# Multi-head attention of two layers written out pair by pair, the next pair's products set between the transposes of this one

### What does this kernel compute?

```python
q = jnp.einsum('blr,rhd->blhd', rmsnorm(cq, q_norm_g), w_uq)         # rank 384, 16 heads of 64 + 32
q_pe = apply_rope(q_pe, cos, sin)
k_nope, v = mla_expand(ckv, w_uk, w_uv)                              # rank 256, 16 heads of 64
sc = jnp.einsum('bqhd,bkhd->bhqk', qn, k_nope) + jnp.einsum('bqhr,bkr->bhqk', qp, k_pe)
p = jax.nn.softmax(sc.astype(F32) * MLA_SCALE, axis=-1)
o = jnp.einsum('bhqk,bkhd->bqhd', p, v)
return (o * jax.nn.silu(z)) @ w_out, ckv, kpe
```

### What was edited?

- The loop over pairs is written out: PE, DVE, ACT, POOL and SP have each pair's instructions one behind the other, with no trips.
- Before the loop come query, key and value of pair 0. Inside, the query, key and value products of pair j + 1 stand between the twelve transposes of pair j: six query steps behind transposes 0 to 5, two key steps behind 6 and 7, three value steps behind 8 to 10. The last pair's transposes stand alone.
- ACT's and DVE's share of that (taking query, key, value out of PSUM; the rotation) is put between their copies of transposed tiles.
- The value has two buffers, `v_h[0]` and `v_h[1]`, in the part of `xT` that is free during attention. PSUM double banks rotate by pair in layer 3 and stay in layer 0.
- adaLN: the rows have a buffer of their own, the products come behind the attention product, and `ada_turn` of pair j stands between score tiles 3 and 4 of pair j + 1 in banks 6 and 7; DVE's adds come behind its seventh maximum there.
- SP issues pair j + 2 ahead of the adaLN loads of pair j, and inside the loop it also loads the first two slabs of `w_out`; POOL splits them behind `weigh` of pairs 6 and 7. After the fence POOL splits only the last two.

```diff
-        def out_pool(pool, kt, done=0):
-
-            tr = D_MODEL // (SLAB // kt) // 2
-            if done:
-                tr -= 1
+        def out_pool(pool, kt):
+
+            tr = D_MODEL // (SLAB // kt) // 2 - 1
...
-        v_h = a_(KEYS // P, P)
...
+        v_h = [behind[:, 5 * LAT + P + n * KEYS:5 * LAT + P + (n + 1) * KEYS].rearrange("p (a b) -> p a b", b=P) for n in range(2)]
...
+        unit_rows = a_(2, 5 * P)
...
+            pair_slab(0)
+            pair_slab(1)
+            if r == 0:
+                sp.wait_ge(S["lat_done"], IN_TILES)
+                ada_units(0)
+            pair_slab(2)
+            for j in range(3, PAIRS + 2):
+                if j < PAIRS:
+                    pair_slab(j)
+                else:
+                    out_slab(sp, t["mla_w_out"][r], KD, j - PAIRS)
+                if r == 0:
+                    ada_units(j - 2)
...
+        def mla_banks(r, j):
+
+            b = j if r else 0
+            return b, b + 1, b + 2
...
+            def ada_turns(j):
+                for v in range(2):
+                    pe.wait_ge(ada_rows_copied, FIRST + 2 * j + v + 1)
+                    ada_turn(pe, bank(6 + v)[:, 0:10], unit_rows[:, v], 5).then_inc(ada_done, 1)
...
+            p = PAIRS * r
+            w = pair_slab()
+            for h in range(2):
+                for k in range(QT):
+                    q_step(p, w, 1 + h, h, k)
+            for k in range(KT):
+                k_step(p, w, 0, k)
+            for m in range(3):
+                v_step(p, w, None, m)
+
+            for j in range(PAIRS):
+                p = PAIRS * r + j
+                last = j == PAIRS - 1
+                b0, b1, b2 = mla_banks(r, j)
+                for n in range(NS):
+                    h, c = divmod(n, 5)
+                    b = big(b0 + n)
+                    if n == 0:
+                        pe.wait_ge(S["q_copied"], 2 * p + 2)
+                        pe.wait_ge(S["q_turned"], 2 * p + 2)
+                        pe.wait_ge(S["k_copied"], 2 * p + 2)
+                        if r == 0 and j:
+                            pe.wait_ge(S["attn_read"], p)
+                    if n == 1:
...
+                    if n == 2 and j:
+                        pe.wait_ge(S["v_copied"] if r == 0 else S["attn_read"], p + 1 if r == 0 else p)
+                    if n >= 3:
+                        pe.wait_ge(S["exp_done"], NS * p + n - 2)
...
+                    if n == 3 and r == 0 and j:
+                        ada_turns(j - 1)
+
+                if not last:
+                    w = pair_slab()
+                for tr in range(12):
+                    h, kt = divmod(tr, 6)
+                    if j == 0 and tr == 0:
+                        pe.wait_ge(S["v_copied"], p + 1)
+                    if r == 0 and tr == 0:
+                        pe.wait_ge(ada_read, FIRST + j)
...
+                    if last:
+                        continue
+                    if tr == 0:
+                        pe.wait_ge(S["exp_done"], NS * p + 8)
+                    if tr == 3:
+                        pe.wait_ge(S["exp_done"], NS * p + 9)
+                    if tr < 6:
+                        q_step(p + 1, w, (b1, b2)[tr // 3], tr // 3, tr % 3)
+                    elif tr < 8:
+                        if tr == 6:
+                            pe.wait_ge(S["q_copied"], 2 * p + 3)
+                            pe.wait_ge(S["q_turned"], 2 * p + 3)
+                        k_step(p + 1, w, b1, tr - 6)
+                    elif tr < 11:
+                        if tr == 8:
+                            pe.wait_ge(S["q_copied"], 2 * p + 4)
+                            pe.wait_ge(S["q_turned"], 2 * p + 4)
+                        v_step(p + 1, w, b2, tr - 8)
...
+                for tr in (1, 3, 5, 7, 9, 11):
+                    h, kt = divmod(tr, 6)
+                    if not last and tr == 3:
+                        q_part(p + 1, b1, 0)
+                    if not last and tr == 7:
+                        q_part(p + 1, b2, 1)
+                    if not last and tr == 9:
+                        k_part(p + 1, b1)
...
+                if not last:
+                    v_part(p + 1, big(b2))
...
+                    if n == 6 and r == 0 and j:
+                        ada_adds(j - 1)
+                for tr in (0, 2, 4, 6, 8, 10):
+                    h, kt = divmod(tr, 6)
+                    if not last and tr == 4:
+                        turn(p + 1, b1, 0)
+                    if not last and tr == 8:
+                        turn(p + 1, b2, 1)
+                    dve.wait_ge(S["probT_done"], 12 * p + tr + 1)
+                    dve.tensor_copy(probT_h[h][:, kt * LAT:(kt + 1) * LAT], bank(6)).then_inc(S["probT_v"], 1)
...
-            loops = PAIRS // 2 - 1
-            with pool.Fori(0, loops) as i:
-                slabs.enter(i, [PAIR_DMAS, PAIR_DMAS])
-                pool_t.enter(i, 4)
-                for u in range(2):
-                    weigh(PAIRS * r + u + 2 * i)
+            split_pair(pool)
+            for j in range(PAIRS):
+                weigh(PAIRS * r + j)
+                if j + 2 < PAIRS:
                     split_pair(pool)
-            pool_t.leave(loops)
-            slabs.leave(loops)
-            weigh(PAIRS * r + PAIRS - 2)
-            split_pair(pool)
-            weigh(PAIRS * r + PAIRS - 1)
+                else:
+                    split_slab(pool)
```

More of the change, by code:

```diff
@@ L806, in mla_sync, with pair_slab @@
-            slabs.leave(PAIRS // 2)
+            def pair_slab(j):
+                slot, free, _, _ = slabs.take(PAIR_DMAS)
+                q, k, v = pair_weights(slot)
+                sp.wait_ge(w_used, free)
+                for c in range(3):
+                    for at, src, n in ((0, 0, QK), (QK, QK - 16, 16), (QK + 16, NOPE, 16)):
+                        sp.dma_start(q[:, c, :, at:at + n], wq[:, c, 2 * j:2 * j + 2, src:src + n]
+                                     ).then_inc(w_loaded[slot][0], 16)
+                for half, (dst, src) in enumerate(((k, wk), (v, wv))):
+                    sp.dma_start(dst, src[:, :, j * P:(j + 1) * P]).then_inc(w_loaded[slot][half], 16)
@@ new lines, in mla_pe, with q_step @@
+            heads = [(h, slice(VDIM * h, VDIM * h + VDIM)) for h in range(2)]
+            def q_step(p, w, b, h, k):
+                slot, _, split = w
+                if h == 0 and k == 0:
+                    pe.wait_ge(w_split, split[0])
+                hi, lo = pair_weights(slot, w_hi)[0], pair_weights(slot, w_lo)[0]
+                mm = split3_tile(pe, big(b), hi[:, k, h], lo[:, k, h], cq_hi[:, k], cq_lo[:, k],
+                                 start=(k == 0), stop=(k == QT - 1))
+                if k == QT - 1:
+                    mm.then_inc(S["q_done"], 1)
@@ new lines, in k_step @@
+            def k_step(p, w, b, k):
+                slot, _, split = w
+                if k == 0:
+                    pe.wait_ge(w_split, split[1])
+                hi, lo = pair_weights(slot, w_hi)[1], pair_weights(slot, w_lo)[1]
+                for c in (slice(0, KEYS // 2), slice(KEYS // 2, KEYS)):
+                    mm = split3(pe, key_cols(big(b))[:, c], hi[:, k], lo[:, k], keyc_hi[:, k, c], keyc_lo[:, k, c],
+                                start=(k == 0), stop=(k == KT - 1))
+                if k == KT - 1:
@@ L994, in mla_pe, with v_step @@
                     mm.then_inc(S["k_done"], 1)
+            def v_step(p, w, b, m):
+                slot, full, _ = w
+                if m == 0:
                     pe.wait_ge(w_loaded[slot][1], full[1])
[L996 to L1001 removed]
@@ new lines, in v_step, with big3 @@
+                wv = pair_weights(slot)[2]
+                for kt in (2 * m, 2 * m + 1):
+                    for k in range(2):
+                        mm = pe.matmul(big3(b)[:, kt * P:(kt + 1) * P], keyc[:, k, kt * P:(kt + 1) * P], wv[:, k],
+                                       start=(k == 0), stop=(k == 1))
+                if m == 2:
+                    slab_through(pe, mm, big3(b)[0:2, 1020:1022], S["v_done"])
+            def big3(b):
+                return last_banks if b is None else big(b)
@@ new lines, in pair_slab @@
+            def pair_slab():
+                slot, _, full, split = slabs.take(PAIR_DMAS)
+                return slot, full, split
+            def ada_turns(j):
[7 more added lines that the diff above has]
+                    q_step(p, w, 1 + h, h, k)
@@ L1130, in mla_dve, with turn, ada_adds @@
-            dve_t.leave(PAIRS // 2)
+            def turn(p, b, h):
+                dve.wait_ge(S["q_done"], 2 * p + h + 1)
+                dve_t.mark(dve.tensor_tensor(q_h[rot, h], wide(big(b))[rot], rope_tab[rot], ALU.mult))
+                dve_t.after(dve.tensor_tensor(rope_tmps[rot, h], wide(big(b))[QK:P], rope_tab[QK:P], ALU.mult))
+                dve.tensor_tensor(q_h[rot, h], q_h[rot, h], rope_tmps[rot, h], ALU.add).then_inc(S["q_turned"], 1)
+            def ada_adds(j):
```

(7 more changed lines are left out.)

298 lines of the change are left out of this document (119 added, 179 removed).

### What did one profiled run look like?

The page is one execution under the profiler, slowest core; times in us unless marked ns, Lnnn a source line. Parts: engine busy times, 40 slices in busy tenths (PEclk is TensorE's granted clock), DMA queues, the critical chain, the costliest instruction groups (busy, mean ns, idle before and its releaser), DMA issues.

```text
span 2961.6 us, 41710 instructions
## 1 busy us (share of the span) xinstructions
PE 2625.3 (89%) x15831; PEld 2172.8 (73%) x15831; DVE 1213.8 (41%) x1844; ACT 937.2 (32%) x1758; POOL 1298.0 (44%) x837
## 2 busy tenths in 40 slices
PE   5998988879999995977998998998999698988887
PEld 3976666769989994976946955964974597866667
DVE  4144434336787775123124313413313203355552
ACT  2234334135565554012312311311311102344421
POOL 3534233535665563523416505613622554444442
PEclk8999999889999997977999999999999799999989
DMA  6243543246444542311212211111121222200011
GB/s 220 72 148 103 159 144 114 87 61 153 122 113 119 137 110 80 97 34 44 72 38 72 72 52 66 63 66 57 58 80 39 82 89 79 58 18 18 23 50 64
DMA packets 315639, 246.83 MB, mean 83 GB/s; under 512 B 63454, under 2 KB 291344, under 8 KB 313972
## 3 DMA queue, kind: packets, MB, share of 16 engines
q1 hardware_dynamic: 309040, 211.69, 24.7%
q10 hardware_dynamic: 2404, 21.22, 1.8%
q0 software_dynamic: 4064, 12.05, 1.7%
HBM read 220.69 MB, written 24.22 MB: 83 GB/s over the span
## 4 chain that ended last, share of the span: by engine, by line
PE 75%; DVE 10%; issue 4%; POOL 3%; ACT 3%; DMA 2%; POOLq 1%; SPq 0%; ACTq 0%; DVEq 0%
PE ps L247 16%; PE ps L249 15%; PE ps L248 15%; PE ps L2147 4%; PE ps L1021 4%; PE ps L1052 2%; PE ps L2158 2%; PE ps L2091 2%; PE ps L1035 2%; PE ps L2107 2%; POOL w_hi L269 2%; DVE room L1693 1%; PE ps L1000 1%; PE ps L464 1%; DVE room_r L664 1%
## 5 line engine op out<-in xcount | busy, mean ns | idle before, releaser
L247 PE MATMUL ps<-h_hi,w_hi 128*128 128x320 f32 x1744 | 573.0, 329 | 65.2 <-DVE h_lo L571 39.8
L248 PE MATMUL ps<-h_lo,w_hi 128*128 128x320 f32 x1744 | 548.3, 314 | 0.0
L249 PE MATMUL ps<-h_hi,w_lo 128*128 128x320 f32 x1744 | 548.1, 314 | 0.0
L269 POOL TENSOR_TENSOR w_hi<-ring,ones 128x1024 fp32r<-128x1024 f32 (+1 forms) x142 | 280.5, 1975 | 495.2 <-DMA ring<-in_ml_w_in_dram 112.6
L247 PE MATMUL ps<-room_r,w_hi 128*128 128x320 f32 (+1 forms) x1280 | 416.1, 325 | 66.6 <-DVE room_r L664 38.3
L248 PE MATMUL ps<-room_r,w_hi 128*128 128x320 f32 (+1 forms) x1280 | 409.0, 319 | 0.0
L249 PE MATMUL ps<-room_r,w_lo 128*128 128x320 f32 (+1 forms) x1280 | 408.6, 319 | 0.0
L247 PEld LDWEIGHTS ps<-h_hi,w_hi 128*128 128x128 f32 x1744 | 337.0, 193 | 77.9 <-issue 58.0
L270 POOL TENSOR_TENSOR w_lo<-ring,w_hi 128x1024 fp32r<-128x1024 f32 (+1 forms) x142 | 350.6, 2469 | 11.1
L248 PEld LDWEIGHTS ps<-h_lo,w_hi 128*128 128x128 f32 x1744 | 337.3, 193 | 0.6
L249 PEld LDWEIGHTS ps<-h_hi,w_lo 128*128 128x128 f32 x1744 | 336.2, 193 | 0.0
(11 more groups left out here) (339 smaller groups left out, 4641.5 us busy)
## 6 DMA issues: line engine op xcount, KB each, us to landing
ring<-in_ssd_w_in_dram SPq DMA_DIRECT2D x48, 512.0 KB, 4.5
ring<-in_ml_w_in_dram SPq DMA_DIRECT2D x48, 512.0 KB, 4.5
room<-acs_rows SPq DMA_DIRECT2D x80, 256.0 KB, 6.3
ring<-in_mla_w_in_dram SPq DMA_DIRECT2D x24, 512.0 KB, 4.8
hT<-in_ada_w_dram SPq DMA_DIRECT2D x8, 1536.0 KB, 7.0
yT<-in_ada_w_dram SPq DMA_DIRECT2D x8, 1536.0 KB, 11.2
x_rows<-xT ACTq DMA_DIRECT2D x8, 1280.0 KB, 7.9
xT<-x_rows ACTq DMA_DIRECT2D x4, 2560.0 KB, 9.1
```

The lines of the kernel that those rows point to most:

```text
L247: pe.matmul(dst, a_hi, b_hi, start=start, stop=False)
L248: pe.matmul(dst, a_hi, b_lo, start=False, stop=False)
L249: return pe.matmul(dst, a_lo, b_hi, start=False, stop=stop)
L269: pool_t.after(pool.tensor_tensor(hi, raw, one.broadcast_to(raw.shape), ALU.mult))
```

### How long did it take before?

| | us |
|---|---|
| median of 3 runs | 2961.68 (2961.37 to 2962.19) |
| the profiled execution, device time | 2963.19 |
| its span, first to last instruction | 2961.6 |

### Faster or slower?

New time over old: 0.9665, so faster.

The changed kernel takes 2861.47 us (median of four runs, 2860.37 to 2865.28) against 2961.52 before: ratio 0.9665, 95% interval 0.9648 to 0.9682. The forecast was 2866. The profiled execution took 2862.43 us, its span 2860.9, 100.7 less than before.

The account below looks back on a forecast made before the run. PE, busy 89% of the span, and its waits were taken as the bound. Gains of 41.8 (layer 0), 25.3 (layer 3) and 28.8 (output products), 95.9 in all, take 2963.2 to 2867.3, median 2866; 8 in 10: 2843 to 2900.

Parts of the forecast that it names:

- Layer 3's pairs: Products between layer 3's transposes fill PE's waits for copies: 31.4 us a pair, 25.3 us gained over seven pairs.
- The change-over: In each pair, PE changing between kinds of product at 8 query and key steps: 0 to 0.20 each, 0.8 us in all.
- from 16.4 to the end of that split (17.3) is 0.9: Query head 0's third rotation step on DVE meets POOL's split: 0 to 1.8 us, taken as 0.9.
- Layer 0's pairs: Layer 3's pair plus adaLN rows 4.45 and the turn 2.6: 38.5 us; 44.7 gained over seven, 41.8 net.
- The turn's term: Layer 0's turn among the scores, with DVE's adds: bounds 1.1 and 3.5 us a pair, 2.6 taken.
- Output product: Behind the fence, POOL idle beside y_lo: first add at 11.4 instead of 24.0, 1.84 less later; 14.4 us, twice 28.8.
- A: Rival, 20%: half clock in layer 0's scores, in each of 8 pairs at 1.84 us: 15 more, 2881.
- B: Rival, 12%: DVE's queue binds, by rotations meeting POOL or late copies: 1 to 3 us a pair, 2880 to 2908.
- C: Rival, 6%: output product gains half because xT or the weights come late, 2880 to 2895.
- D: Rival, 14%: more hidden: no change-over cost, no new waits, turn absorbed; 2828 at the extreme, 2847 likelier.
- E: Rival, 3%: slower; PE's clock stays at half through transposes and products, 209 us more over 14 pairs, 3075.
- F: Rival, 1%: the change doesn't do what it says; a buffer ties pair j + 1 to pair j, 2960.

Follow-up runs that it names:

- the run with fills: Changed kernel plus sixteen POOL fills of 1024 elements per partition, reading nothing, behind the fence ahead of both attention layers' output products: 2863.17 us, ratio 0.9667.
- the hold: Changed kernel with POOL's split of the next weights held, behind a pair's probabilities, until DVE's second rotation for the next pair: 2863.03 us, ratio 0.9666.
- added reads: Changed kernel plus eight POOL operations with two SBUF operands behind the fence, ahead of both attention layers' output products: 2884.86 us, ratio 0.9741.

### Why was the prediction right, and where it was not?

*Layer 3's pairs.* 31.64 us against 31.4; 22.5 gained against 25.3. Several terms were off and partly cancelled. The change-over, 0.8 a pair, is nothing: 0.15 behind transposes. The step "from 16.4 to the end of that split (17.3) is 0.9" was right in size (1.83 against 0.82), but PE waits about 1 us for the copy behind it where 0.4 was forecast: the first query step begins at 10.6 behind the first score, as forecast (10.7), and without the change-over PE wants the copy earlier. Nor was it forecast that PE's first products behind a wait are slower: 0.66 for four transposes instead of 0.44, 1.13 for eight value matmuls instead of 0.89. Holding POOL back gives 0.96 us a pair back. Not forecast was the pair in which POOL splits a whole slab of `w_out`: the step takes 2.8 and the pair 32.78. That head 1's step is nearly free (0.82 to 1.0), that the earlier trace rows' first two steps are free beside POOL (0.82 and 0.84 here), and the 0.4 at value step 0 (0.42) were right.

*Layer 0's pairs.* 37.52 against 38.5. The turn's term was mis-sized: 2.6 was put, "since PE waits little in the scores", and it is 1.4 (37.52 less 31.64 less the rows' 4.45). Its products take 2.13, but in layer 3 PE waits 1.8 there for exponentials, and the turn covers that; the additions, 0.33 on the chain (0.92 before in DVE's timeline), add little where they stand. That 1.2 less, and 0.2 more in what layer 3 has too, is the difference. The run with the turn behind its rows shows what moving it is worth, 9 us: 5 of waiting and the rest of clock. Last pair: 2.3 given back against 2.9.

*Output product.* 11.8 and 1.9 us in layer 0 against 12.6 and 1.8: 27 in two layers (26.8 alone) against 28.8. The first y_lo is ready when it was said to be (PE starts 2.2 us behind the fence); PE's first tile takes 10.0 us from there where 9.3 was put, a part at half clock (PEclk 0.95 over the stage). In layer 3 the first addition is where it was forecast (11.2 against 11.4), but the second tile gave 0.7 and not 1.8: the forecast took layer 0's stage for both. The shared-port rule of the Trainium skill ("SBUF — State Buffer", section "SBUF: two separate sides"), cited with the forecast, is borne out: 2.3 us beside POOL's reads. It says further that a GpSimd instruction which only writes SBUF doesn't contend with two SBUF inputs of DVE, and the run with fills agrees (0.82).

*Unrolling: 0.* Nothing speaks against it (24.7 against 26.8 with the products left behind, more falls of the clock among them); it wasn't run by itself.

*Not forecast:* the clock's share. Before, PEclk was 0.95 and 0.97 over the seven pairs of the two attention stages; now it is 1.00 over fourteen pairs. That is 1.9 us in each of two pairs of layer 3, and most of the 2.1 in its last part. The price shows in the run with the products behind.

*Rivals.* A happened once, in the last pair; four of my own variants have falls among the scores, in up to six pairs, so it was close. B happened in small (1 us a pair, the port and not the queue's order: the hold took it away). C no. D in part: no change-over cost, and the turn's 2.6 down to 1.4. E no: PEclk is 1.00 over sections of transposes with products between them; the Trainium skill's sentence that the full clock does not engage for transposes ("TensorE: Matmul & The Clock Gate", Part 4: PE-mode transpose) isn't what this trace shows where they are mixed with products. F no. That the total came within 4.5 us owes something to errors of both signs: layer 0's pairs 4.9 us better and its end 0.6, layer 3's pairs 2.8 worse, the output products 1.6 worse, the first scores and layer 3's end 3.1 better. The clock's part of these was not in the forecast, so there the agreement is luck.

### What carries over to other kernels?

Independent products set into an engine's waits pay twice: for the wait, and for the clock that the wait would have cost (the products behind the transposes cost 76 us, where 45 to 55 were expected from the waits and some 30 are falls of the clock). A POOL operation that reads SBUF belongs where DVE has no instruction with two SBUF operands; taking two slabs' splits from behind the fence to ahead of it was 27 us over two layers. Before taking a further wait out, look at what then stands in a row on PE: the hold of POOL gained 5 us in layer 3 and lost 7 in layer 0, until the two-column products there were taken apart.

### What did the runs show of the hardware?

- Granted clock and small products. Twenty products of two columns in a row (2.13 us) are followed, in four or five of six pairs among scores (with the hold), in six of six (with the products behind the transposes) and in every second pair among transposes, by a stretch at the lower of the two levels (1.2 GHz); ten and ten, 2.7 us apart, are followed by none in six pairs, nor are four (0.51 us). In the changed kernel, without the hold, where PE waits about 1 us longer for a copy in each pair, the same twenty among scores were followed by none in six pairs and by one in the seventh; this is so in five traces (the changed kernel twice, the runs with added reads, with fills, and with the hold in layer 3 alone). In three of the five that seventh pair has a second fall, with the same instructions in it (33.5 us against 31.6), so the instructions alone don't settle where the clock falls. Why a longer wait should spare the clock stays open.
- DVE with two SBUF operands: 0.82 us alone, 2.3 beside POOL operations that read SBUF, 0.82 beside POOL's fills. With one operand in PSUM, 0.82 to 0.84 beside a POOL operation that reads SBUF.
- PE goes from transposes to split products and back without a measurable charge: 0.15 for the first matmul of 320 columns, like any other, and 0.44 for each four transposes between them.
